# Raw keys, with their reciprocal norms applied as the scale of each key block's exponential

### What is the reference?

```python
q = rms_norm(qkv[:, :, g, 0], q_norm[g])          # over the 64 entries of a head
k = rms_norm(qkv[:, :, g, 1], k_norm[g])
s = einsum("nbqhd,nbkhd->nhbqk", qb, kb) * (Dh ** -0.5) - slopes * dist
o = softmax over the valid keys of the band (128 steps back) @ v
# the three groups are merged by their softmax denominators
o = sum(softmax(lses) * outs); y = (o * silu(z)) @ w_out
```

### What does the change do?

Key items come first in each triple of items. Keys are copied from their bank as they are (VectorE), squared on GpSimd, and summed over a head by matmuls that have 128 keys as weights and two columns of ones as moving data, so that the sum stands with one key on each partition. Ln and Exp of these small tiles give the reciprocal norms, which are the per-partition scale of the exponential of the scores; as each block of 128 keys has its own scale, a pack's exponential is cut into its two or four blocks. The weight of the key norm is folded into that of the queries. The queries' norm matmul is issued after the whole of the next item's projection, and their multiply comes one step later. The products with the reciprocal denominators are written in place, and some buffers move in the arena. The loads of the next pair's weights are issued by GpSimd between the squares.

```diff
-ITEMS = [(kind, 0, r) for r in range(4) for kind in "qkv"]
-ITEMS += [(kind, g, 0) for g in (1, 2) for kind in "qkv"]
+ITEMS = [(kind, 0, r) for r in range(4) for kind in "kqv"]
+ITEMS += [(kind, g, 0) for g in (1, 2) for kind in "kqv"]
 ITEMS += [("z", 0, r) for r in range(4)]
-ITEMS += [(kind, g, r) for r in (1, 2, 3) for g in (1, 2) for kind in "qkv"]
+ITEMS += [(kind, g, r) for r in (1, 2, 3) for g in (1, 2) for kind in "kqv"]
...
+KNORMS = [(0, 3)] + [(g, r) for r in range(4) for g in (1, 2)]
+NK = len(KNORMS)
...
         def norm_sum(t):
             hp, it = divmod(t, NI)
-            n = 24 * hp + QK_BEFORE[it]
+            n = 12 * hp + Q_BEFORE[it]
             e.wait_ge(sem["sq"], n + 1)
             take(4, "ln_q", n + 1)
-            e.matmul(banks[4][:, :], lhsT=bdones, rhs=sqt[n % 2][:, :], start=True, stop=True).then_inc(sem["nrm_mm"], 1)
-        def has_norm(t):
+            e.matmul(banks[4][:, :], lhsT=bdones, rhs=sqt[:, :], start=True, stop=True).then_inc(sem["nrm_mm"], 1)
+        def key_norms(t):
+            hp, it = divmod(t, NI)
+            _, g, r = ITEMS[it]
+            n = NK * hp + KNORMS.index((g, r))
+            e.wait_ge(sem["ksq"], 12 * hp + K_BEFORE[it] + 1)
+            take(4, "ln_k", n + 1)
+            src, nblk = (sqk0, 16) if g == 0 else (sqkr, 4)
+            for blk in range(nblk):
+                mm = e.matmul(banks[4][:, 2 * blk:2 * blk + 2], lhsT=src[:, 128 * blk:128 * blk + 128],
+                              rhs=bdones[:, 0:128:64], start=True, stop=True)
+            mm.then_inc(sem["kn_mm"], 1)
+        def is_kind(t, kind):
             at = item_at(t)
-            return at is not None and ITEMS[at[1]][0] in "qk"
+            return at is not None and ITEMS[at[1]][0] == kind
...
-                    if dc == 5 and has_norm(t - 1):
-                        norm_sum(t - 1)
...
+            if is_kind(t - 1, "q"):
+                norm_sum(t - 1)
+            if is_kind(t - 3, "k") and ITEMS[(t - 3) % NI][1:] in KNORMS:
+                key_norms(t - 3)
...
         def rstd(hp, it):
-            n = 24 * hp + QK_BEFORE[it]
+            n = 12 * hp + Q_BEFORE[it]
             e.wait_ge(sem["nrm_mm"], n + 1)
-            if n >= 2:
-                e.wait_ge(sem["qk"], n - 1)
-            e.activation(out=sdt[n % 2][:, :], in_=banks[4][:, :], func=AF.Ln,
+            if n >= 1:
+                e.wait_ge(sem["q_scaled"], n)
+            e.activation(out=sdt[:, :], in_=banks[4][:, :], func=AF.Ln,
                          scale=1.0 / 64, bias=epsb[:, 0:1]).then_inc(sem["ln_q"], 1)
             e.wait_ge(sem["ln_q"], n + 1)
-            e.activation(out=sdt[n % 2][:, :], in_=sdt[n % 2][:, :], func=AF.Exp, scale=-0.5).then_inc(sem["rstd_q"], 1)
+            e.activation(out=sdt[:, :], in_=sdt[:, :], func=AF.Exp, scale=-0.5).then_inc(sem["rstd_q"], 1)
+        def key_rstd(hp, it):
+            _, g, r = ITEMS[it]
+            n = NK * hp + KNORMS.index((g, r))
+            e.wait_ge(sem["kn_mm"], n + 1)
+            nk = 32 if g == 0 else 8
+            dst = rk0[:, :, :] if g == 0 else rkr[g, (4 * hp + r) % NREG]
+            e.activation(out=lnk[:, n % 2, 0:nk], in_=banks[4][:, 0:nk], func=AF.Ln,
+                         scale=1.0 / 64, bias=epsb[:, 0:1]).then_inc(sem["ln_k"], 1)
+            e.wait_ge(sem["ln_k"], n + 1)
+            e.activation(out=dst.rearrange("p b h -> p (b h)"), in_=lnk[:, n % 2, 0:nk], func=AF.Exp,
+                         scale=-0.5).then_inc(sem["rk"], 1)
         def square(t, hp, it):
-            n = 24 * hp + QK_BEFORE[it]
+            n = 12 * hp + Q_BEFORE[it]
             e.wait_ge(sem["item_mm"], t + 1)
-            if n >= 2:
-                e.wait_ge(sem["nrm_mm"], n - 1)
-            e.activation(out=sqt[n % 2][:, :], in_=banks[it % 4][:, :], func=AF.Square).then_inc(sem["sq"], 1)
+            if n >= 1:
+                e.wait_ge(sem["nrm_mm"], n)
+            e.activation(out=sqt[:, :], in_=banks[t % 4][:, :], func=AF.Square).then_inc(sem["sq"], 1)
...
         def exp_scores(hp, a):
             h, g, r, jobs = PACKS[a]
-            tot = jobs[-1][2] + jobs[-1][1]
+            if a == 0 or a >= NP0:
+                e.wait_ge(sem["rk"], NK * hp + (0 if g == 0 else KNORMS.index((g, r))) + 1)
             e.wait_ge(sem["s_mm"], NP * hp + a + 1)
             if g == 0:
-                dst = P0[h][:, (a % 8) * 512:(a % 8) * 512 + tot]
+                dst = P0[h][:, (a % 8) * 512:]
                 if hp > 0 and a % 8 == 0:
                     e.wait_ge(sem["pv_mm"], NU * (hp - 1) + 19 + 3 * h)
             else:
                 n = NU * hp + a - NP0
-                dst = PT[n % 4][:, 0:tot]
+                dst = PT[n % 4]
                 if n >= 4:
                     e.wait_ge(sem["pv_mm"], n - 3)
-            e.activation(out=dst, in_=banks[5][:, 0:tot], func=AF.Exp).then_inc(sem["pexp"], 1)
+            for i, (kb, ncol, off) in enumerate(jobs):
+                rk = rk0[:, kb, h:h + 1] if g == 0 else rkr[g, (4 * hp + r) % NREG][:, kb % 4, h:h + 1]
+                x = e.activation(out=dst[:, off:off + ncol], in_=banks[5][:, off:off + ncol], func=AF.Exp, scale=rk)
+                if i == len(jobs) - 1:
+                    x.then_inc(sem["pexp"], 1)
...
             at = pack_at(t - LAG - 3)
             if at and PACKS[at[1]][1] == 2:
                 denominators(*at)
+            at = item_at(t)
+            if at and ITEMS[at[1]][0] == "q":
+                square(t, *at)
             at = item_at(t - 1)
-            if at and ITEMS[at[1]][0] in "qk":
+            if at and ITEMS[at[1]][0] == "q":
                 rstd(*at)
+            at = item_at(t - 3)
+            if at and ITEMS[at[1]][0] == "k" and ITEMS[at[1]][1:] in KNORMS:
+                key_rstd(*at)
             at = item_at(t)
-            if at:
-                hp, it = at
-                kind, g, r = ITEMS[it]
-                if kind in "qk":
-                    square(t, hp, it)
...
+        def scores_done(g, hp, r):
             if g == 0:
                 if hp > 0:
                     e.wait_ge(sem["s_mm"], NP * (hp - 1) + NP0)
+            elif 4 * hp + r >= NREG:
+                hp_, r_ = ring_before(hp, r)
+                e.wait_ge(sem["s_mm"], NP * hp_ + NP0 + 6 * (r_ + 1))
+        def scale(t, hp, it):
+            _, g, r = ITEMS[it]
+            n = 12 * hp + Q_BEFORE[it]
+            e.wait_ge(sem["rstd_q"], n + 1)
+            scores_done(g, hp, r)
+            for h in range(2):
+                dst = q0[h][:, 512 * r:512 * r + 512] if g == 0 else qr[g, h][:, (4 * hp + r) % NREG, :]
+                a = e.scalar_tensor_tensor(out=dst.rearrange("p (j i) -> p j i", j=4),
+                                           in0=banks[t % 4][:, :].rearrange("p (i j) -> p j i", j=4),
+                                           scalar=gq8[:, 3 * h + g:3 * h + g + 1],
+                                           in1=sdt[:, :].rearrange("p (i j) -> p j i", j=4),
+                                           op0=ALU.mult, op1=ALU.mult)
+            a.then_inc(sem["q_scaled"], 1)
+        def keep_keys(t, hp, it):
+            _, g, r = ITEMS[it]
+            e.wait_ge(sem["item_mm"], t + 1)
+            scores_done(g, hp, r)
+            if g == 0:
+                if hp > 0:
+                    e.wait_ge(sem["ksq"], 12 * (hp - 1) + 4)
+            elif 4 * hp + r >= NREG:
+                hp_, r_ = ring_before(hp, r)
+                e.wait_ge(sem["ksq"], 12 * hp_ + K_BEFORE[ITEMS.index(("k", g, r_))] + 1)
+            src = banks[t % 4][:, :]
+            if g == 0:
+                dst, src = block_order(k0, r), src.rearrange("p (b l) -> p b l", l=32)
             else:
-                if r == NREG:
-                    e.wait_ge(sem["s_mm"], NP * hp + NP0 + 6)
-                elif hp > 0:
-                    e.wait_ge(sem["s_mm"], NP * (hp - 1) + NP0 + 6 * (r + 2))
-            def by_class(ap):
-                return ap.rearrange("p (i j) -> p j i", j=4)
-            if kind == "k" and g == 0:
-                e.scalar_tensor_tensor(out=block_order(k0, r), in0=i0.rearrange("p (b l) -> p b l", l=32),
-                                       scalar=vecs[:, V_KG:V_KG + 1], in1=i1.rearrange("p (b l) -> p b l", l=32),
-                                       op0=ALU.mult, op1=ALU.mult).then_inc(sem["qk"], 1)
-            elif kind == "k":
                 dst = kr[g][:, (4 * hp + r) % NREG, :]
                 if g == 2:
-                    dst, i0, i1 = dst.rearrange("p (j i) -> p j i", j=4), by_class(i0), by_class(i1)
-                e.scalar_tensor_tensor(out=dst, in0=i0, scalar=vecs[:, V_KG + g:V_KG + g + 1], in1=i1,
-                                       op0=ALU.mult, op1=ALU.mult).then_inc(sem["qk"], 1)
-            else:
-                for h in range(2):
-                    dst = q0[h][:, 512 * r:512 * r + 512] if g == 0 else qr[g, h][:, (4 * hp + r) % NREG, :]
```

(107 more changed lines are left out.)

### Where does the old version spend its time?

One profiled execution on the slowest core, in us unless ns is written; L12 is line 12 of the kernel. 1 busy time (PEld: TensorE's weight loads), 2 busy tenths in 40 slices (PEclk: granted clock), 3 DMA queues, 4 the chain that ended last, 5 costly groups with the idle time before them and its releaser, 6 DMA issues.

```text
span 1282.5 us, 27388 instructions; the slowest of 8 cores (1275.7 to 1282.5 us)
## 1 busy us (share of the span) xinstructions
PE 1124.7 (88%) x8875; PEld 648.2 (51%) x9024; DVE 861.8 (67%) x1374; ACT 795.0 (62%) x1327; POOL 159.8 (12%) x192
## 2 busy tenths in 40 slices
PE   1389999579968989989989989989989999999798
PEld 1345555234434556556556556556556555555543
DVE  2435766368986657757757757857757866775776
ACT  4232222335565678877877887887887877887610
POOL 2312433110224100000000000000000000000000
PEclk9689999789989999999999999999999999999899
DMA  9926797795103603203113023022121230310524
GB/s 232 203 48 122 172 206 158 150 157 90 34 1 58 108 10 59 47 10 55 30 30 55 11 49 50 15 50 35 30 50 19 42 55 9 51 34 10 148 99 164
DMA packets 73062, 94.78 MB, mean 74 GB/s; under 512 B 37952, under 2 KB 46944, under 8 KB 72928
## 3 DMA queue, kind: packets, MB, share of 16 engines
q0 software_dynamic: 22032, 48.87, 24.1%
q1 hardware_dynamic: 34384, 39.98, 10.4%
q10 hardware_dynamic: 16512, 4.19, 1.5%
HBM read 121.42 MB, written 20.46 MB: 111 GB/s over the span
## 4 chain that ended last, share of the span: by engine, by line
PE 67%; ACT 13%; issue 9%; DMA 5%; DVE 3%; SPq 1%; POOL 1%; ACTq 0%; DVEq 0%; another core or an unknown queue 0%; POOLq 0%
PE bank L567 27%; PE bank L448 9%; PE bank L602 5%; PE bank L554 4%; PE bank L636 4%; ACT arena L828 3%; PE bank L485 3%; DMA xs<-x 3%; PE bank L628 3%; PE bank L533 3%; ACT arena L796 3%; PE bank L619 3%; PE bank L498 2%; ACT arena L806 2%; PE bank L465 1%
## 5 line engine op out<-in xcount | busy, mean ns | idle before, releaser
L567 PE MATMUL bank<-hT,arena 128*128 128x512 bf16 x1992 | 492.9, 379 | 3.9 <-DVE hT L1026 1.1
L1104 DVE SCALAR_TENSOR_TENSOR arena<-bank,gq,arena 128x512 bf16<-128x512 f32 x192 | 210.3, 1137 | 138.5 <-ACT arena L799 138.5
L567 PEld LDWEIGHTS bank<-hT,arena 128*128 128x128 bf16 x2048 | 192.5, 97 | 183.2 <-issue 1.4
L828 ACT ACTIVATE arena<-bank 128x512 bf16<-128x512 f32 (+1 forms) x320 | 179.5, 561 | 32.2 <-PE bank L602 31.7
L796 ACT ACTIVATE arena<-bank,epsb 128x512 f32<-128x512 f32 x192 | 131.9, 687 | 103.6 <-PE bank L533 82.9
L602 PE MATMUL bank<-arena 128*128 128x256 bf16 (+1 forms) x768 | 118.5, 250 | 33.6 <-ACT arena L828 29.6
L799 ACT ACTIVATE arena<-arena 128x512 f32<-128x512 f32 x192 | 121.2, 631 | 17.6
L554 PE MATMUL bank<-arena,hT 128*128 128x128 bf16 x2048 | 124.8, 219 | 0.0
L448 PE MATMUL bank<-hT,arena 128*128 128x512 bf16 x508 | 116.5, 385 | 5.2 <-DVE hT L926 3.4
L806 ACT ACTIVATE arena<-bank 128x512 bf16<-128x512 f32 x192 | 112.8, 588 | 12.9 <-PE bank L567 10.7
L554 PEld LDWEIGHTS bank<-arena,hT 128*128 128x128 bf16 x2048 | 119.1, 106 | 1.0
(11 more groups left out here) (104 smaller groups left out, 1391.1 us busy)
## 6 DMA issues: line engine op xcount, KB each, us to landing
arena<-w POOLq DMA_DIRECT2D x80, 256.0 KB, 4.7
arena<-ada_w POOLq DMA_DIRECT2D x24, 512.0 KB, 8.8
xs<-x SPq DMA_DIRECT2D x16, 512.0 KB, 18.8
y<-xs SPq DMA_DIRECT2D x16, 512.0 KB, 2.6
arena<-w POOLq DMA_DIRECT2D x8, 512.0 KB, 10.7
conv_in<-arena SPq DMA_DIRECT2D x32, 128.0 KB, 5.5
arena<-conv_in SPq DMA_DIRECT2D x8, 512.0 KB, 5.6
conv_out<-arena SPq DMA_DIRECT2D x32, 128.0 KB, 6.1
```

The costliest lines, as they stand in the source:

```text
L567: mm = e.matmul(banks[b][:, :], lhsT=w[:, dc, :], rhs=hT[:, dc, r * 512:(r + 1) * 512], start=(dc == 0), stop=(dc == 7))
L828: e.activation(out=dst, in_=banks[5][:, 0:tot], func=AF.Exp).then_inc(sem["pexp"], 1)
L1104: a = e.scalar_tensor_tensor(out=dst.rearrange("p (j i) -> p j i", j=4), in0=by_class(i0), scalar=gq8[:, 3 * h + g:3 * h + g + 1], in1=by_ ...
```

### How long did it take before?

| what | value |
|---|---|
| time, median of 3 runs | 1288.32 us (1286.64 to 1289.1) |
| the profiled execution: time, span | 1284.36 us, 1282.5 us |
| busy over the span: PE, DVE, ACT, POOL | 88%, 67%, 62%, 12% |
| the same in the stretch 500 to 1200 us, of 700 us | 661.11, 492.46, 562.90, 39.13 us |
| chain that ended last | PE 67%, ACT 13%, issue 9%, DMA 5%, DVE 3% |
| ACT L799 (Exp of the norm, 128x512) | x192, mean 631 ns |
| ACT L806 (square of a query or key item, 128x512) | x192, mean 588 ns |
| PE L567 on the chain that ended last, 8 matmuls of 512 columns in a row | 1.73 us |
| DVE L1104 (queries), L1099 (keys, groups 1 and 2), L1092 (keys, group 0) | mean 1137, 941, 751 ns (L1092 over 640 to 1180 us) |
| DVE L1120 (copy of values from a bank, 128x512) | mean 682 ns (over 640 to 1180 us) |

### Did it help?

Run time went up by 2.4%.

| kernel | median | ratio to before, 95% interval |
|---|---|---|
| before | 1288.45 us (1286.64 to 1289.1) | |
| changed | 1338.47 us (1318.62 to 1360.58) | 1.024 (1.022 to 1.026) |

The change made the kernel slower. Two executions of the changed kernel (1357.95 and 1360.58 us) ran with a lower clock on four cores, and the ratio leaves them out; the others took 1318.62, 1319.0 and 1319.74 us. The 1318.8 us of the first two, some 31 us above before, is the number to explain.

What follows compares the result with a forecast made beforehand. TensorE was taken to bound the attention stage, only just, with stalls from ScalarE. Savings of 6 and 15 us less 10 us of new stall gave about 11 us: 1277 us predicted, range 1250 to 1306 us.

Steps and rivals of the forecast that it cites:

- The norm matmul behind the next projection no longer waits for its square: up to 15 us: TensorE's 15.3 us idle before the norm matmuls, for the squares, would go: up to 15 us saved.
- Some 10 us of new stall: Four-block packs' exponentials take about 1.3 instead of 0.59 us before the score bank frees, in 64 packs: some 10 us lost.
- The relief: On TensorE, 6 us saved from norm matmuls and up to 15 us from no longer waiting for squares.
- ScalarE's prices: On ScalarE 183 us removed, about 126 us added for exponential starts and scales, 35 us for small Ln and Exp; some 20 net gain.
- TensorE's 6 us from fewer norm columns: On TensorE, 96 norm matmuls (21 us) give way to 384 tiny ones (about 15 us): 6 us saved.
- GpSimd and VectorE "have slack": VectorE and GpSimd were said to have slack; VectorE's multiply of 0.94 or 0.75 us becomes a 0.68 us copy.
- The other side: Exponentials hold the score bank 0.5 us longer in each of 64 four-block packs: 1305 us; slower by over 0.2%, chance 0.33.

### Why was the prediction wrong?

The prediction said 1277 us, faster with a chance of 0.55, in a range up to 1306 us; measured were about 1319 us, a ratio of 1.024.

**The main cause.** Two parts of the change lengthen ScalarE's hold on the single bank of the scores: the norm matmul that comes only behind the next projection, and the exponentials cut into key blocks with a scale of their own. With the norm matmul put back inside the projection alone the changed kernel took 1283.2 us, with whole exponentials alone 1284.6 us, with both 1253.0 us, against 1318.8 us. And the kernel before, with nothing but its norm matmuls (of queries and keys) moved behind, took 1318.2 us for 1285.6 us. The rest of the change is worth about 33 us (1253.0 for 1285.6 us); each of the two parts costs about as much as that gain, and so one gain less two costs gives 31 to 33 us slower.

**"The norm matmul behind the next projection no longer waits for its square: up to 15 us" — the step that failed.** The waits did go, from 15.3 to 0.0 us, but not by the move: with the norm matmul back inside the projection they are 0.0 us as well, and in the kernel before with its norm matmuls moved they are 20.6 us. And the place of that matmul also sets when ScalarE may begin Ln and Exp, and ScalarE runs its program in order: the exponentials that free the score bank stand behind them. In the trace of the changed kernel the score matmuls ended at 802.73 us and their exponentials began at 804.03 us, after 1.37 us of waiting for the norm matmul and 1.3 us of norm. TensorE's idle time before the score matmuls rose from 33.6 to 59.9 us, and the step behind a value item from 2.11 to 2.49 us. A gain of 15 us was booked where the runs show a cost of 32 us (1284.6 to 1253.0 us, with whole exponentials) to 36 us (1318.8 to 1283.2 us, with cut ones): the prediction followed TensorE's own wait and not what the moved matmul releases.

**"Some 10 us of new stall" from the cut exponentials — the right mechanism, mis-sized.** This term counted only the 64 packs of four blocks, and about 0.7 us of each in part. With whole exponentials and nothing else undone 34 us came back (1318.8 to 1284.6 us), with the norm matmul back inside the projection 30 us (1283.2 to 1253.0 us). All 320 packs hold the bank longer, those of two blocks too. Besides, one step behind the gate items took 3.0 to 3.8 us instead of 2.2 us in 29 of the 64 pairs of the eight cores, some 4.5 us for a core; in the pair looked at (core 1) the granted clock there was 0.59, behind 4 us in which TensorE was busy 1.99 us. With whole exponentials no pair had it. That the idle time is what lowered the clock is argued from this and not shown, as the same idle time came without it in the other pairs.

**The relief was put too low.** Six us for fewer norm columns and the 15 us of waits were booked. What is left of the change without the two lengthenings gained 33 us. No run divides this gain.

**ScalarE's prices were near.** The added starts and scales of the exponentials were put at about 126 us; the 768 exponentials are 277.5 us busy against 179.5 us, 98 us, as instructions that follow one another overlap. The 0.1 us for a per-partition scale measured 93 ns (654 for 561 ns). The Trainium skill, page "ScalarE: Activation LUTs", section "What ACT_TABLE_LOAD costs", says that each per-partition pointer operand adds about 93 ns and that back-to-back instructions overlap by about 93 ns; the trace agrees with the first and comes near the second, the overlap being 2 x 468 - 830, 106 ns, for a pair of 256-column exponentials that took 0.83 us together. The 144 small Ln and Exp took 19.4 + 15.2 = 34.6 us, as put (35 us). ScalarE's busy time fell by 33.5 us, some 20 expected. None of this decides the time: ScalarE is 58% busy, and what counts is when it gets to the exponential.

**TensorE's 6 us from fewer norm columns** were 21 us less 15 us for 384 tiny matmuls, by estimate from 64-column ones. The tiny ones were busy 20.3 us, so that by busy time next to nothing is left of the 6 us; no run isolates it.

**GpSimd and VectorE "have slack"** held. The squares slow the masks from 420 to 657 ns on average, and with the squares cut to 32 columns the masks took 431 ns and the kernel 1320.3 us, no better.

**The other side**, that the kernel gets slower, was named with the right mechanism, a score bank held longer than assumed, but as a matter of the four-block packs alone, and at 1305 us. That sum does not come out either: 0.5 us more in each of 64 packs is 32 us, and on 1277 us it gives 1309 us.

### What carries over to other kernels?

When a small operation is moved later on one engine to spare that engine a wait, ask what the operation releases, and what stands behind it in the released engine's program: here the move was to save 15 us of TensorE's waits, which it did not, and it cost 32 to 36 us, because ScalarE does the norm before the exponential that frees the only score bank. The busy share does not warn of it (ScalarE fell from 62% to 58%), and the idle time before the score matmuls does not always (27.7 us for 33.6 us in the kernel before with its norm matmuls moved, which took 33 us more); the length of a step, taken from the starts of one recurring operation, does. A change that bundles a relief with two lengthenings of the same hold is worth taking apart: without those two it was 2.5% faster than before instead of 2.4% slower. The cut can't simply be dropped, since each key block needs its own scale (with one scale for a pack the kernel computes something else), but the place of the norm matmul is free, and with it alone put back the kernel was 0.3% faster than before.

### What did the runs show of the hardware that was not expected?

A mask multiply of VectorE with both inputs in SBUF, 0.42 us by itself, took 1.26 us when a GpSimd square of 1.14 us had begun just before it; the two rows, from the changed kernel in order of time:

```profile
801.95 1.14 POOL L1382 TENSOR_TENSOR arena<-arena 128x512 bf16<-128x512 bf16 x1 [5.21 <-DVE arena L1165]
802.11 1.26 DVE L1193 TENSOR_TENSOR arena<-arena 128x512 bf16<-128x512 bf16 x1
```

It ended 0.28 us after the square did. So did all 60 masks of this core that began behind the start of a square and were held, whether they began 0.04 or 0.44 us behind it: they took from 1.28 down to 0.88 us. They were held until the square was done, and not slowed in proportion. Fourteen more began 0.04 to 0.05 us behind a square and took their 0.41 us; there the square took 1.36 us, where those that held a mask took 1.03 to 1.15 us. The Trainium skill, page "SBUF — State Buffer", section "Who interferes with whom", says that a VectorE instruction with two SBUF inputs and a GpSimd instruction that reads SBUF exclude one another, the later one being blocked until the first is done; the 60 held masks agree, while of the fourteen the record has the square begin first and yet the mask go through. Here it cost 40 us of VectorE's busy time and nothing of the kernel's.

The granted clock behind the gate items also came as a surprise: with cut exponentials 4 us with 1.99 us busy on TensorE were followed by 4 us at a granted clock of 0.57, with whole ones 4 us with 2.55 us busy by 4 us at 1.00. With cut exponentials and the norm matmul inside, 33 of 64 pairs had a step there longer by 0.8 to 1.6 us, with whole exponentials none. So a stall may be paid for twice, though in this kernel not each time.
